# The sums of weights in a Strassen-Winograd gate/up product: made by accumulating DMAs on GpSimd's queue instead of on VectorE

**Trace summary.** One profiled execution on the slowest core, in us unless ns is written; L12 is line 12 of the kernel. 1 busy time (PEld: TensorE's weight loads), 2 busy tenths in 40 slices (PEclk: granted clock), 3 DMA queues, 4 the chain that ended last, 5 costly groups with the idle time before them and its releaser, 6 DMA issues.

```text
span 1985.0 us, 35099 instructions
## 1 busy us (share of the span) xinstructions
PE 1953.0 (98%) x14489; PEld 1928.4 (97%) x14489; DVE 1495.6 (75%) x2150; ACT 962.9 (49%) x1507; POOL 58.6 (3%) x80
## 2 busy tenths in 40 slices
PE   6999999999999999999999999999999999999998
PEld 6999999999999999999999999999988999999998
DVE  7869669678889688588797884895476796875974
ACT  7536335337756345245554452453265663552542
POOL 0000000002200000000000000000010000000000
PEclk9999999999999999999999999999999999999999
DMA  3322222322222223223212322233200122232221
GB/s 140 110 80 107 86 86 86 107 75 80 81 88 85 83 88 110 92 87 107 75 69 86 107 86 86 89 115 107 84 22 1 65 102 90 87 107 69 102 96 59
DMA packets 55152, 172.70 MB, mean 87 GB/s; under 512 B 6320, under 2 KB 12752, under 8 KB 54976
## 3 DMA queue, kind: packets, MB, share of 16 engines
q1 hardware_dynamic: 52624, 165.50, 24.2%
q0 software_dynamic: 784, 3.04, 0.4%
q10 hardware_dynamic: 1584, 1.90, 0.3%
HBM read 167.72 MB, written 3.69 MB: 86 GB/s over the span
## 4 chain that ended last, share of the span: by engine, by line
PE 89%; DVE 6%; ACT 2%; issue 2%; ACTq 0%; POOL 0%; POOLq 0%; DVEq 0%
PE ps L591 45%; PE ps L564 39%; DVE gw L1430 1%; PE ps L825 1%; PE ps L850 1%; PE ps L932 1%; PE ps L835 1%; DVE raw L1460 1%; DVE rstd L1681 1%; DVE gw_f L1764 0%; PE ps L690 0%; DVE w_lo L1430 0%; DVE raw L1467 0%; ACT xs_hi L1150 0%; ACT w_hi L986 0%
## 5 line engine op out<-in xcount | busy, mean ns | idle before, releaser
L591 PE MATMUL ps<-xs_hi,gw 128*128 128x288 f32 x4928 | 995.5, 296 | 19.0 <-DVE gw L1430 15.8
L591 PEld LDWEIGHTS ps<-xs_hi,gw 128*128 128x128 f32 x4928 | 794.9, 188 | 22.4 <-DVE gw L1430 17.1
L591 PE MATMUL ps<-xs_lo,gw 128*128 128x288 f32 x2464 | 727.8, 295 | 0.0
L591 PEld LDWEIGHTS ps<-xs_lo,gw 128*128 128x128 f32 x2464 | 463.4, 188 | 0.3
L1430 DVE TENSOR_TENSOR gw<-raw,gw 128x1024 fp32r<-128x1024 f32 (+1 forms) x352 | 382.3, 1089 | 51.5 <-ACT gw L1008 31.6
L564 PE MATMUL ps<-act_hi,w_hi 128*128 128x288 f32 x1648 | 352.8, 296 | 0.9 <-DVE w_lo L1430 0.7
L564 PE MATMUL ps<-act_lo,w_hi 128*128 128x288 f32 x1648 | 352.7, 296 | 0.0
L564 PE MATMUL ps<-act_hi,w_lo 128*128 128x288 f32 x1648 | 352.6, 296 | 0.0
L986 ACT ACTIVATE w_hi<-raw 128x1024 fp32r<-128x1024 f32 (+1 forms) x140 | 141.2, 1009 | 379.5 <-PE ps L564 375.8
L564 PEld LDWEIGHTS ps<-act_hi,w_hi 128*128 128x128 f32 x1648 | 265.4, 189 | 1.3 <-issue 1.3
L564 PEld LDWEIGHTS ps<-act_lo,w_hi 128*128 128x128 f32 x1648 | 265.5, 189 | 0.0
(11 more groups left out here) (210 smaller groups left out, 1987.0 us busy)
## 6 DMA issues: line engine op xcount, KB each, us to landing
raw<-w_gu SPq DMA_DIRECT2D x176, 512.0 KB, 4.1
raw<-w_dn SPq DMA_DIRECT2D x32, 512.0 KB, 3.6
raw<-w_dn SPq DMA_DIRECT2D x32, 384.0 KB, 3.2
raw<-w_dn SPq DMA_DIRECT2D x32, 320.0 KB, 3.0
raw<-w_rec SPq DMA_DIRECT2D x20, 512.0 KB, 3.3
raw<-w_dn SPq DMA_DIRECT2D x32, 192.0 KB, 3.1
raw<-w_out SPq DMA_DIRECT2D x8, 512.0 KB, 3.3
raw<-w_q SPq DMA_DIRECT2D x8, 512.0 KB, 3.3
```

Source lines behind the costliest of these rows:

```text
L591: ins = nc.tensor.matmul(ps[:, bank, 0:HT], gv(wt, w)[:, 0, p * P:(p + 1) * P], xb(xt, p, b)[:, 0, :], start=start and i == n == 0, stop=s ...
```

**Old kernel.**

| | before |
|---|---|
| time, median of 2 runs | 1984.73 us |
| profiled execution's own span | 1985.0 us |
| TensorE matmuls busy | 1953.0 us (98%) |
| VectorE busy | 1495.6 us (75%) |
| ScalarE busy | 962.9 us (49%) |
| GpSimd busy | 58.6 us (3%) |
| mean DMA traffic | 87 GB/s |
| sum for X1 and X4, 88 times | 107.2 us, 1218 ns each |

**Computes.**

```python
D_MODEL = 1024
D_FF = 2816   # ((8 * D_MODEL // 3 + 127) // 128) * 128

def swiglu(x, w_gu, w_down):
    gu = x @ w_gu
    return (jax.nn.silu(gu[..., :D_FF]) * gu[..., D_FF:]) @ w_down
...
for l in range(DEPTH):
    x = x + 0.5 * swiglu(rms_norm(x, p['ffn1_norm'][l]), p['ffn1_w_gu'][l], p['ffn1_w_down'][l])
    ...   # recurrent block (l = 0) or window attention (l = 1)
    x = x + 0.5 * swiglu(rms_norm(x, p['ffn2_norm'][l]), p['ffn2_w_gu'][l], p['ffn2_w_down'][l])
```

**Change tried.** The load of a pair writes the block A21 twice, to the places of X1 and of X4, so there are three load DMAs and 256 KB more are written. Then three accumulating DMAs (add to what the target holds, from SBUF to SBUF) on GpSimd's queue make the sums: A22 and A11 on the two copies of A21 for X1 and X4 (512 KB), X1 on A11 for X2 (256 KB), and X2 on A12 for X3 (256 KB), each behind the landing of the one before. VectorE's operations for them are gone, but for pair 0, whose sums stay there. ScalarE's casts wait for the DMAs' semaphores instead. GpSimd gets the calls for the other 87 pairs in its program order.

```diff
@@ -245,6 +245,9 @@
         raw_landed = [sem(f"raw_landed{i}") for i in range(4)]
         kv_landed = sem("kv_landed")
         pair_landed = [sem(f"pair_landed{i}") for i in range(2)]
+        x14_landed = [sem(f"x14_landed{i}") for i in range(2)]
+        x2_landed = [sem(f"x2_landed{i}") for i in range(2)]
+        x3_landed = [sem(f"x3_landed{i}") for i in range(2)]
         stored = sem("stored")
         side_stored = sem("side_stored")
 
@@ -417,6 +420,13 @@
             at = BW * STD_BLOCK[slot_of[j]]
             return raw[:, at:at + KT[j] * P]
 
+        def sums_wait(eng, made, landed, g):
+
+            if g == 0:
+                eng.wait_ge(made, 1)
+            else:
+                eng.wait_ge(landed[g % 2], 16 * ((g + 1) // 2))
+
         def xb(s, p, first, n=1):
             at = p * X_BLOCKS + first
             return s[:, at * HT:(at + n) * HT].rearrange("p (b n) -> p b n", b=n)
@@ -477,10 +487,12 @@
             def load_pair(g):
 
                 f, u = divmod(g, FT)
-                gate_row, up_row = (A["w_gu"][2 * FT * f + 2 * u + i] for i in range(2))
-                for row, at in ((gate_row, R_A11), (up_row, R_A21)):
-                    sp.dma_start(pair_raw(g, at, 2), row.rearrange("p (b n) -> p b n", b=2)).then_inc(
-                        pair_landed[g % 2], 16)
+                gate_row, up_row = (A["w_gu"][2 * FT * f + 2 * u + i].rearrange("p (b n) -> p b n", b=2)
+                                    for i in range(2))
+
+                for at, n, src in ((R_A11, 2, gate_row), (R_X1, 2, up_row[:, 0:1, :].broadcast_to([P, 2, BW])),
+                                   (R_A22, 1, up_row[:, 1:2, :])):
+                    sp.dma_start(pair_raw(g, at, n), src).then_inc(pair_landed[g % 2], 16)
 
             def pair(g, g0, c0):
                 if g - g0 >= 2:
@@ -991,7 +1003,7 @@
                     prep(j + 2)
 
             def hi_a(g):
-                act.wait_ge(pair_landed[g % 2], 32 * (g // 2 + 1))
+                act.wait_ge(pair_landed[g % 2], 48 * (g // 2 + 1))
                 if g:
                     act.wait_ge(p2_done, g)
                 nc.scalar.activation(gv(g_hi, A11, 2), pair_raw(g, R_A11, 2), ACT.Copy).then_inc(a_hi_made, 1)
@@ -1002,13 +1014,13 @@
                 nc.scalar.activation(gv(g_hi, A22), pair_raw(g, R_A22), ACT.Copy).then_inc(a22_hi_made, 1)
 
             def hi_x12(g):
-                act.wait_ge(x2_made, g + 1)
+                sums_wait(act, x2_made, x2_landed, g)
                 if g:
                     act.wait_ge(p6_done, g)
                 nc.scalar.activation(gv(g_hi, X1, 2), pair_raw(g, R_X1, 2, 3), ACT.Copy).then_inc(x12_hi_made, 1)
 
             def hi_x43(g):
-                act.wait_ge(x3_made, g + 1)
+                sums_wait(act, x3_made, x3_landed, g)
                 if g:
                     act.wait_ge(p7_done, g)
                 nc.scalar.activation(gv(g_hi, X4, 2), pair_raw(g, R_A21, 2, 3), ACT.Copy).then_inc(x43_hi_made, 1)
@@ -1456,9 +1468,9 @@
 
             def sum_x14(g):
 
-                dve.wait_ge(pair_landed[g % 2], 32 * (g // 2 + 1))
-                nc.vector.tensor_tensor(pair_raw(g, R_X1, 2), pair_raw(g, R_A21).broadcast_to([P, 2, BW]),
-                                        pair_raw(g, R_A22, 2), ALU.add).then_inc(x14_made, 1)
+                dve.wait_ge(pair_landed[g % 2], 48 * (g // 2 + 1))
+                nc.vector.tensor_tensor(pair_raw(g, R_X1, 2), pair_raw(g, R_X1, 2), pair_raw(g, R_A22, 2),
+                                        ALU.add).then_inc(x14_made, 1)
 
             def sum_x23(g):
 
@@ -1514,14 +1526,12 @@
                     hidden(g - 1)
                 lo_a22(g)
                 if g + 1 < g1:
-                    sum_x14(g + 1)
                     lo_a(g + 1)
                 else:
                     prep(c0)
                 if g > g0:
                     hid_lo(g - 1, g - 1 - g0)
                 if g + 1 < g1:
-                    sum_x23(g + 1)
                     lo_x12(g + 1)
                 else:
                     prep(c0 + 1)
@@ -1548,8 +1556,6 @@
                 lo_a(g + 2)
                 hidden(g)
                 lo_a22(g + 1)
-                sum_x14(g + 2)
-                sum_x23(g + 2)
                 hid_lo(g, 0)
                 lo_x12(g + 2)
 
@@ -1588,9 +1594,7 @@
                         if last:
                             split_x(s, m, stat_out)
                         elif m == 5:
-                            sum_x14(g1)
                             lo_a(g1)
-                            sum_x23(g1)
                         elif m == 6:
                             lo_x12(g1)
                     if f == c == 0:
@@ -1691,8 +1695,6 @@
                                                    ALU.add).then_inc(dve_evac, 1)
                     if m < 6:
                         prep_next(j)
-                    if m == 6:
-                        sum_x23(g)
                     if m == KD - 1:
                         add_square(m - 1, stat)
                     if m % 2 == 0:
@@ -1710,8 +1712,6 @@
                         lo_x12(g)
                     else:
                         add_square(m, stat)
-                    if m == 4:
-                        sum_x14(g)
                 prep_next(j0 + KD - 1)
 
             def lru_constants():
@@ -2011,6 +2011,21 @@
         @block.gpsimd
         def _(pool):
 
+            def weight_sums(g):
+
+                pool.wait_ge(pair_landed[g % 2], 48 * (g // 2 + 1))
+                pool.dma_start(pair_raw(g, R_X1, 2), pair_raw(g, R_A22, 2), accum_op=ALU.add).then_inc(
+                    x14_landed[g % 2], 16)
+                pool.wait_ge(x14_landed[g % 2], 16 * ((g + 1) // 2))
+                pool.wait_ge(a_lo_made, g + 1)
+                pool.dma_start(pair_raw(g, R_A11), pair_raw(g, R_X1), accum_op=ALU.add).then_inc(x2_landed[g % 2], 16)
+                pool.wait_ge(x2_landed[g % 2], 16 * ((g + 1) // 2))
+                pool.dma_start(pair_raw(g, R_A12), pair_raw(g, R_A11), accum_op=ALU.add).then_inc(x3_landed[g % 2], 16)
+
+            def sums_of(g0, g1):
+                for g in range(g0, g1):
+                    weight_sums(g)
+
             pool.wait_ge(x12_lo_made, 1)
             pool.dma_start(ident[:, :], A["ident"]).then_inc(misc_loaded, 16)
             pool.dma_start(sinks[:, :], A["sinks"]).then_inc(misc_loaded, 16)
@@ -2018,6 +2033,7 @@
             pool.dma_start(A["cv_out"], A["cache_v"][:, DEC_SEQ:, :]).then_inc(side_stored, 16)
 
             pool.dma_start(st_in, A["st_in"]).then_inc(state_loaded, 16)
+            sums_of(1, FT)
 
 
             def save_conv(m):
@@ -2052,6 +2068,7 @@
             pool.wait_ge(h_saved, KD)
             pool.wait_ge(conv_saved, KD)
             pool.dma_start(A["st_out"], st_out).then_inc(side_stored, 16)
+            sums_of(FT, 2 * FT + 3)
             pool.wait_ge(dve_evac, evac(base["kv"]))
             for g in range(N_KV):
                 ins = nc.gpsimd.tensor_copy(kdup[64 * (1 - g):64 * (1 - g) + 64, g, :], kdup[64 * g:64 * g + 64, g, :])
@@ -2062,6 +2079,7 @@
             for g in range(N_KV):
                 pool.dma_start(A["k_new"][64 * g:64 * g + 64, :], kdup[64 * g:64 * g + 64, g, keep]).then_inc(side_stored, 16)
             pool.dma_start(A["v_new"], v_t[:, keep]).then_inc(side_stored, 16)
+            sums_of(2 * FT + 3, 3 * FT)
             pool.wait_ge(side_stored, 16 * 6)
             pool.wait_ge(p4_done, FT * 3)
             pool.dma_start(dist, A["dist"]).then_inc(att_loaded, 16)
@@ -2080,6 +2098,7 @@
                 nc.gpsimd.tensor_scalar(alibi[:, h % 2, :], dist, 2.0 ** (-8.0 * (h + 1) / N_HEADS), None,
                                         ALU.mult).then_inc(alibi_made, 1)
 
+            sums_of(3 * FT, 4 * FT)
 
             for half in range(2):
                 pool.wait_ge(inv_kept, half + 1)
```

**After the run.**

| | before | after |
|---|---|---|
| time, median of 2 runs | 1984.73 us | 2381.68 us |
| profiled execution's own span | 1985.0 us | 2377.1 us |
| TensorE matmuls busy | 1953.0 us | 2081.4 us |
| VectorE busy | 1495.6 us | 1286.1 us |
| GpSimd busy | 58.6 us | 284.0 us |

A forecast was written before the change was run, and what follows sets the result against it. The prediction took TensorE to set the end, with the two small DMAs stretching a once-a-pair loop to 14.7 us, past TensorE's 11.19. Sum: 1985 + 210 = 2195 us, predicted as 2190, range 2040 to 2400.

The forecast's parts named there:

- TensorE sets the end and VectorE's freed time is worth nothing, or 19 us at most: Whole kernel: TensorE is busy 98% of the span; VectorE's freed time lies beside the path, giving back at most 19 us.
- A loop of 6.2 us beside X2 and X3, and 5.0 us of room: Once-a-pair loop: casts, low parts and hidden product take 6.2 us, leaving X2 and X3 5.0 us within TensorE's 11.19.
- The prices of the two DMAs: X2 and X3 in the pair loop: 4.7 us and 3.8 us, together 8.5, making the loop 14.7 us, 3.5 over.
- The number of stalled steps: Chunks of pairs: first step fits, later ones stall 3.5 us, less 1; 53 us a feed-forward, 210 in four.
- The strongest case against it: X2 and X3 in the pair loop: each lands in about 2.5 us, loop hidden, 1983 us; within 2% had chance 0.15.

**Why the prediction was right.**

The forecast was 2190 us, slower by latency in a loop that runs once a pair, with a range of 2040 to 2400; measured were 2381.7 us. The mechanism was right, and one term of its sum, the length of the first of the two DMAs in the loop, was too small: the loss was 397 us where 205 were forecast, and the time lies only 18 us inside the range.

The cause of the 397 us is latency in that loop, not work. VectorE's sums had cost 1.4 us of it for X2 and X3; the two accumulating DMAs that replace them, one behind the other, cost 10.5 us, and the loop grew past TensorE's pace. With X1 and X4 alone made by DMA the kernel took 1982.8 us, as before; with X2 and X3 alone, 2261.4 us. The other 120 us come only when both are done: then the load is larger and X2's DMA goes out 1.1 us nearer to it, and takes 6.4 us instead of 3.3.

**TensorE sets the end and VectorE's freed time is worth nothing, or 19 us at most.** Right. VectorE lost 209.5 us of work; with only the sum for X1 and X4 moved away it lost 90 us, and the ratio was 0.9995 (0.9985 to 1.0005). The 15.4 us that TensorE then still waited for VectorE lie, 13.3 of them, at the start.

**A loop of 6.2 us beside X2 and X3, and 5.0 us of room** before it is longer than TensorE's 11.19 us a pair. Right. The part on VectorE took the same 3.23 us before and after. The loop closes with measured medians: 6.2 + 0.49 (hand-over to GpSimd, seen as "issue" in the chain) + 6.4 (X2) + 0.28 (hand-over) + 3.3 (X3) = 16.7 us, and the median spacing of pairs in a chunk was 16.8 us. With X3 alone by DMA, and VectorE's sums for X1, X4 and X2 left in the loop, the sum gave 11.9 us; 12.1 were measured, and a time of 2024.7 us: nearly hidden, as 5.0 us of room implies.

**The prices of the two DMAs.** This is the mis-sized term. I had 4.7 us for X2, 3.8 for X3 and nothing for the hand-overs, 8.5 us in all; measured were 6.4, 3.3 and 0.8, which is 10.5. X3 was cheaper than I thought, and X2 much dearer, because it is issued 1.7 us behind a load of 1.25 MB and waits for it: the forecast had seen that they meet, and put 0.9 us on it where 3.1 were measured. Four runs show the cause. With X2 and X3 cut to a quarter of their bytes X2 still took 4.9 us, and X3 2.3. As plain copies, X2 took 5.4 us and X3 2.3. With most of the load issued some 2.7 us earlier (the time from the end of the low part of X4 and X3 to that of A22's) X2 took 3.8 us, and the kernel 2229.2 us instead of 2381.7. With the load held until X2 had landed X2 took 3.3 us, but X3 met the load, took 7.9 us, and the kernel 2483.9 us.

The Trainium skill's page "DMA: Bandwidth & Descriptors" says that transfers started by different engines run on the same 16 DMA engines and interleave (section "Issuing engines are not separate DMA queues"); the runs agree, 3.3 us alone against 6.4 and 7.9 beside a load. Its fit for GpSimd's queue (section "Anatomy of one DMA — SWDGE (gpsimd) path"), about 2.0 us plus the bytes at 436 GB/s, gives 2.6 us for 256 KB as an estimate; the plain copy measured here took 2.3, which is what counts for this kernel, and the accumulation 3.3, for which the fit has no term.

**The number of stalled steps.** Right. The forecast let the first step of a chunk fit and every later one stall: 4 in a chunk of 6 pairs, 6 in one of 8, which is 64 steps of 3.5 us less 1 us of slack in each of the 12 chunks, some 210 us. In the trace the first steps were 1.2 us longer on average and the 64 later ones 5.5 us each, 349 us. So about 130 of the 190 us between forecast and measurement come of the price of the two DMAs. The rest is terms that the forecast had at nothing, or as slack: 13 us in first steps, 29 around the chunks' ends, and the 12 us of slack that did not show.

**The strongest case against it**, that the small accumulations take 2.5 us each and the loop stays hidden, did not happen; even a copy, at 2.3 us, kept X2 at 5.4 behind the load and the kernel at 2227.4 us.

**A rival that the profile offered falls.** In the kernel after, TensorE waited 234.0 us for a copy by ScalarE that stands behind a cast waiting for X2, and its granted clock fell during the pauses. With that copy moved ahead of the cast those waits went to other operations, and the time stayed, 2380.5 us; the mean granted clock rose from 0.938 to 0.966 and this bought nothing either.

**What stays open.** Whether X2 waits in the DMAs' queues or for SBUF or HBM behind them, no run tells apart; and as the run with a quarter of the bytes kept the number of packets, none tells what fewer packets would do. How the 29 us around the chunks' ends arise stays open too. No version here beats the kernel before; with the sums of X1 and X4 alone by DMA it is equal to it, and VectorE has 90 us more to spare.

**What to carry to other kernels.**

Before moving work off a busy engine, ask whether that engine's time is on the path, and then price the replacement by latency: an operation of 0.7 us that stands in a loop of dependences once a stage must not become a DMA of 3.3 us unless the loop has that much room. Sum the loop link by link, with the hand-overs, and compare it with the pace of the engine that sets the end; only the excess is paid, but it is paid at every step. A DMA in such a loop is to be priced beside whatever load is in flight with it, issued just ahead or just behind. Moving the load's issue can be worth nearly as much as shrinking the DMA: 1 MB of it issued 2.7 us earlier gave back 152 us, copies in place of additions 154, a quarter of the bytes 186, and the last two leave the sums, or three quarters of them, out. But look at what the load meets next: held back until X2 had landed, it cost 102 us more.

**What the runs showed of the hardware.**

**TensorE's clock halves in the pauses.** Windows of 1 us in the kernel after; columns are the window, its length, the busy time of PE, PEld, DVE, ACT and POOL, the granted clock, the DMA share and GB/s:

```profile
368.00:369.00 1.00, 0.00 (x0) 0.00 (x0) 0.00 (x0) 0.00 (x0) 0.00 (x0) 1.00 0.20 35
369.00:370.00 1.00, 0.00 (x0) 0.00 (x0) 0.00 (x0) 0.82 (x1) 0.56 (x2) 0.96 0.00 0
...
372.00:373.00 1.00, 1.00 (x6) 1.00 (x6) 0.92 (x2) 0.27 (x1) 0.00 (x0) 0.50 0.99 178
...
376.00:377.00 1.00, 1.00 (x7) 1.00 (x6) 0.96 (x3) 0.13 (x1) 0.00 (x0) 0.63 0.00 0
377.00:378.00 1.00, 1.00 (x10) 1.00 (x9) 0.76 (x3) 1.00 (x2) 0.00 (x0) 1.00 0.00 0
```

TensorE stood still for 4.3 us, until 370.7; about 370 the granted clock fell to 0.50, that is 1.2 of 2.4 GHz, and stayed there for some 6 us, over most of which TensorE was busy again. The counts in brackets include matmuls that began in the window before; by their starts there are 4 or 5 in a microsecond at 0.50 and 7 or 8 after it. That is where most of the 128 us more of TensorE's busy time and the mean of 317 ns instead of 296 come from. The Trainium skill's page "TensorE: Matmul & The Clock Gate" gives the same two levels for an idle and a busy TensorE (section "What's actually happening"); the trace agrees. In this kernel TensorE waits for the loop anyway, and the edit that raised the mean clock from 0.938 to 0.966 left the time as it was.

**VectorE and GpSimd got in each other's way.** With GpSimd making the sums, a VectorE subtraction of two SBUF inputs took 3.43 us beside a GpSimd addition instead of 1.22; VectorE's busy time was 154 us above that of the changed kernel, and the kernel took 76 us more than with the sums on VectorE. The Trainium skill's page "SBUF — State Buffer" (section "Who interferes with whom") says that a VectorE instruction with two SBUF inputs contends with a GpSimd instruction that reads SBUF, and the trace agrees: the addition had begun 0.09 us before it, and 3.43 us is about what is left of its 2.43 and then the subtraction's own 1.22.

**The price of adding.** An accumulating DMA of 256 KB within SBUF took 3.3 us alone and a plain copy 2.3 us; a quarter of the bytes, in as many packets, took 2.3 us with adding. For the same 94.28 MB on GpSimd's queue the packets took 21.7% of the DMA engines' time with adding and 10.9% without, of spans of 2377 and 2225 us.
